# VectorE's order inside an expert turn: weight splits ahead of the up unit's sums, token selection in five pieces

## What was changed

Within a pair, VectorE now does: the gate unit's sums, the split for the pair's first unit, the low part of the product of the pair before (`rest(f - 1)`), the split for the pair's second unit, then the up unit's sums and the product. Before, the second split came behind the up unit's sums and product, and the low part of the product behind that. The last pair's low part follows after the loop. The selection is made one token tile at a time in pairs f = 1 to 5. TensorE's wait before the gate unit of pair f is on the sums of the gate and up units of pair f - 2 instead of that pair's low part, as the PSUM banks come free with the sums. ScalarE loads its table for SiLU by an instruction ahead of the first turn.

```diff
                     if f >= 2:
-                        pe.wait_ge(sem["sglu_v"], it * GF + (f - 1))
+                        pe.wait_ge(sem["sums_v"], it * (2 * GF) + (2 * f - 2))
...
+            table("silu_and_others")
             split_turn(0, -1)
             turned(0)
             turn(0)
...
-            def select(e, it):
-
-                cp(KC[0:TT, :].rearrange("p (i o) -> p i o", o=1), expert(KEY[0:TT, :, :], e), "kc_v")
-                dve.wait_ge(sem["kc_v"], it + 1)
-                for i in range(NT):
-                    dve.tensor_scalar(SelG[0:TT, i, :], cn("slots", slice(0, TT)), KC[0:TT, i:i + 1], None, ALU.is_equal)
...
+            def select(e, it, i):
+
+                if i == 0:
+                    cp(KC[0:TT, :].rearrange("p (i o) -> p i o", o=1), expert(KEY[0:TT, :, :], e), "kc_v")
+                    dve.wait_ge(sem["kc_v"], it + 1)
+                dve.tensor_scalar(SelG[0:TT, i, :], cn("slots", slice(0, TT)), KC[0:TT, i:i + 1], None, ALU.is_equal)
+                if i == NT - 1:
...
+                def rest(f):
+                    dve.wait_ge(sem["sahi_a"], it * GF + (f + 1))
+                    tt(AG[:, f, 1, :], AFG[:, f % 2, :], AG[:, f, 0, :].bitcast(F32), ALU.subtract, "sglu_v")
+
                 for f in range(GF):
                     af, sg = AFG[:, f % 2, :], SGG[:, f % 2, :]
                     dve.wait_ge(sem["unit_done"], it * EU + (base + 2 * f + 1))
                     both(sg, f % 2, "sums_v")
                     split_turn(it, 2 * f)
+                    if f:
+                        rest(f - 1)
+                    split_turn(it, 2 * f + 1)
                     dve.wait_ge(sem["unit_done"], it * EU + (base + 2 * f + 2))
                     both(af, 2 + f % 2, "sums_v")
                     dve.wait_ge(sem["sums_v"], it * (2 * GF) + (2 * f + 2))
                     dve.wait_ge(sem["ssilu_a"], it * GF + (f + 1))
                     tt(af, af, sg, ALU.mult, "saf_v")
-                    split_turn(it, 2 * f + 1)
-                    dve.wait_ge(sem["sahi_a"], it * GF + (f + 1))
-                    tt(AG[:, f, 1, :], af, AG[:, f, 0, :].bitcast(F32), ALU.subtract, "sglu_v")
...
-                    if f == 4:
-                        select(e1, it + 1)
+                    if 1 <= f <= NT:
+                        select(e1, it + 1, f - 1)
...
+                rest(GF - 1)
...
+            for i in range(NT):
+                select(0, 0, i)
```

More of the change, by code:

```diff
@@ L2296, in expert @@
                 return ap[:, :, e:e + 1] if isinstance(e, int) else ap[:, :, bass.ds(e, 1)]
-            def select(e, it):
-                cp(KC[0:TT, :].rearrange("p (i o) -> p i o", o=1), expert(KEY[0:TT, :, :], e), "kc_v")
-                dve.wait_ge(sem["kc_v"], it + 1)
-                for i in range(NT):
-                    dve.tensor_scalar(SelG[0:TT, i, :], cn("slots", slice(0, TT)), KC[0:TT, i:i + 1], None, ALU.is_equal)
[L2304 to L2309, removed]
+            def select(e, it, i):
[4 more added lines that the diff above has]
+                if i == NT - 1:
+                    g = GH[0:TT, :, e, :] if isinstance(e, int) else \
+                        GH[0:TT, :, bass.ds(e, 1), :].rearrange("p i o w -> p i (o w)")
+                    cp(GE[0:TT, :, 0:2], g.bitcast(F32), "selg_v")
+                    if isinstance(it, int) and it == 0:
+                        addresses()
+                    dve.tensor_scalar(expert(KEY[0:TT, :, :], e), expert(KEY[0:TT, :, :], e), float(-CAP), None, ALU.add)
             def slots(it):
@@ L2364, in _ @@
             final = dve.value_load(NI[0:1, 0:1], min_val=EXPERTS - 1, max_val=EXPERTS * ROUNDS - 1)
-            select(0, 0)
+            for i in range(NT):
+                select(0, 0, i)
             slots(0)
```

## The computation

```python
def _moe(h, w_router, b_router, w_g, w_u, w_d):
    logits = (h @ w_router).astype(jnp.float32) + b_router.astype(jnp.float32)
    probs = jax.nn.softmax(logits, axis=-1)
    topv, topi = lax.top_k(probs, TOP_K)
    topv = topv / jnp.sum(topv, axis=-1, keepdims=True)
    gates = jnp.sum(jax.nn.one_hot(topi, N_EXPERTS, dtype=jnp.float32) * topv[..., None], axis=-2)
    y = jnp.zeros(h.shape, jnp.float32)
    for e in range(N_EXPERTS):
        y = y + gates[..., e:e + 1] * _swiglu(h, w_g[e], w_u[e], w_d[e]).astype(jnp.float32)
    return y.astype(h.dtype)
...
def _swiglu(h, wg, wu, wd):
    return (jax.nn.silu(h @ wg) * (h @ wu)) @ wd
```

## Where the time went without the edit

| | before |
|---|---|
| median time of 3 runs | 2109.68 us |
| profiled execution, its own time | 2111.83 us |
| span of its profile | 2110.1 us |
| TensorE matmul busy | 1886.1 us (89%) |
| VectorE busy | 1192.0 us (56%) |
| ScalarE busy | 874.6 us (41%) |
| granted TensorE clock, mean | 0.937 |
| mean DMA rate | 129 GB/s |

### Profiler output for the unedited kernel

The page is one execution under the profiler, slowest core; times in us unless marked ns, Lnnn a source line. Parts: engine busy times, 40 slices in busy tenths (PEclk is TensorE's granted clock), DMA queues, the critical chain, the costliest instruction groups (busy, mean ns, idle before and its releaser), DMA issues.

```text
span 2110.1 us, 35352 instructions
## 1 busy us (share of the span) xinstructions
PE 1886.1 (89%) x14245; PEld 1796.3 (85%) x14245; DVE 1192.0 (56%) x1787; ACT 874.6 (41%) x1305; POOL 186.5 (9%) x226
## 2 busy tenths in 40 slices
PE   4999999877999999969999897877999999999983
PEld 4988987776999999969889787767999999999983
DVE  3765444366333333346654344566787788788872
ACT  5542133614322222155321335244565555555542
POOL 2022200002000000010321000000000000000020
PEclk9999998798999999989999888988999999999995
DMA  4211021014933233222111210235777777778773
GB/s 147 82 51 42 21 72 55 26 64 166 373 94 105 74 96 108 76 55 83 41 41 31 72 45 26 64 109 157 249 265 231 235 262 244 242 248 260 226 219 86
DMA packets 74993, 271.20 MB, mean 129 GB/s; under 512 B 13728, under 2 KB 16176, under 8 KB 72832
## 3 DMA queue, kind: packets, MB, share of 16 engines
q1 hardware_dynamic: 63328, 219.77, 32.9%
q0 software_dynamic: 11552, 49.81, 7.1%
HBM read 234.22 MB, written 35.32 MB: 128 GB/s over the span
## 4 chain that ended last, share of the span: by engine, by line
PE 73%; DVE 14%; ACT 7%; issue 4%; DMA 2%; POOL 1%; DVEq 0%; POOLq 0%; SPq 0%; ACTq 0%
PE ps L633 71%; DVE sb_w_lo L2292 4%; DVE sb_s L1652 2%; ACT sb_s L1165 2%; DVE sb_s L1660 1%; DVE sb_afg L2328 1%; ACT sb_w_hi L1153 1%; ACT L1165 1%; DVE sb_h_lo L1652 1%; DVE sb_w_lo L1643 1%; PE ps L1093 1%; DMA sb_w_raw<-in_wd 1%; PE ps L750 1%; ACT sb_ga L1165 1%; POOL sb_y L491 0%
## 5 line engine op out<-in xcount | busy, mean ns | idle before, releaser
L633 PE MATMUL ps<-sb_h_hi,sb_w_hi 128*128 128x260 f32 x1952 | 578.7, 296 | 31.4 <-DVE sb_h_lo L1652 25.8
L633 PE MATMUL ps<-sb_h_hi,sb_w_lo 128*128 128x260 f32 x1952 | 563.2, 289 | 0.0
L633 PE MATMUL ps<-sb_h_lo,sb_w_hi 128*128 128x260 f32 x1952 | 562.5, 288 | 0.0
L633 PEld LDWEIGHTS ps<-sb_h_hi,sb_w_hi 128*128 128x128 f32 x1952 | 381.0, 195 | 46.6 <-issue 28.3
L1153 ACT ACTIVATE sb_w_hi<-sb_w_raw 128x1024 fp32r<-128x1024 f32 (+2 forms) x144 | 153.9, 1070 | 602.0 <-PE ps L633 601.9
L633 PE MATMUL ps<-sb_hg,sb_w_hi 128*128 128x320 f32 x1408 | 377.9, 353 | 15.3 <-DVE sb_w_lo L2292 8.5
L633 PEld LDWEIGHTS ps<-sb_h_lo,sb_w_hi 128*128 128x128 f32 x1952 | 380.7, 195 | 3.3 <-issue 3.1
L1582 ACT ACTIVATE sb_w_hi<-sb_w_raw 128x1024 fp32r<-128x1024 f32 (+1 forms) x241 | 276.1, 1146 | 251.3 <-PE ps L633 236.5
L633 PEld LDWEIGHTS ps<-sb_h_hi,sb_w_lo 128*128 128x128 f32 x1952 | 380.0, 195 | 0.0
L1643 DVE TENSOR_TENSOR sb_w_lo<-sb_w_raw,sb_w_hi 128x1024 fp32r<-128x1024 f32 (+2 forms) x144 | 181.6, 1262 | 324.6 <-ACT sb_w_hi L1153 324.6
L633 PE MATMUL ps<-sb_hg,sb_w_lo 128*128 128x160 f32 x1408 | 331.9, 236 | 0.0
(11 more groups left out here) (260 smaller groups left out, 2384.5 us busy)
## 6 DMA issues: line engine op xcount, KB each, us to landing
sb_w_raw<-in_wgu SPq DMA_DIRECT2D x223, 512.0 KB, 4.0
sb_w_raw<-in_wd SPq DMA_DIRECT2D x80, 704.0 KB, 6.8
sb_w_raw<-in_wz SPq DMA_DIRECT2D x62, 512.0 KB, 3.5
rows_y<-sb_s POOLq DMA_DIRECT2D x16, 1280.0 KB, 29.7
sb_w_raw<-in_wo SPq DMA_DIRECT2D x16, 384.0 KB, 3.1
rows_y<-sb_x POOLq DMA_DIRECT2D x16, 320.0 KB, 5.5
sb_x<-in_xT SPq DMA_DIRECT2D x8, 260.0 KB, 5.5
rows_h<-sb_rows POOLq DMA_DIRECT2D x5, 416.0 KB, 5.2
```

The lines of the kernel that those rows point to most:

```text
L633: return pe.matmul(out, lhsT, rhs, start=start, stop=stop, skip_group_check=True)
```

## Forecast, written ahead of the run

TensorE was taken to bound the expert turns, stopping for low weights; nine ordinary pairs at 0.3 us and about 1 us for the selection pair give some 3.7 us a turn, 30 us over eight: 2080 us, between 2070 and 2100.

## On the chip

New time over old: 0.9932, so faster.

The kernel after takes 2098.07 us (median of 5 runs, 2095.40 to 2099.58) against 2113.50 us of the kernel before, timed beside it (5 runs, 2106.89 to 2115.64). The ratio is 0.9932 with a 95% interval of 0.9912 to 0.9951: 0.68% faster, about 14 us.

What follows compares the result with a forecast made beforehand.

Steps and rivals of the forecast that it cites:

- The cause of the gain: Expert turns: VectorE begins the next up unit's split only after sums and product, so its weights come roughly 0.3 us late.
- So nearly all pairs should run at TensorE's pace: Expert turns: with the earlier split, VectorE's work per pair stays near 3.8 to 4.0 us, below TensorE's 4.12.
- done 2.9 us after the gate unit's sums begin, needed at 4.1: Moved split in a pair: starts about 1.8 us after the gate sums begin, ends at 2.9, ahead of need at 4.1.
- the forecast of 3.7: Expert turns: some 3.7 us a turn given back, or 30 us over eight turns.
- the down units do not change: Down units of the expert turns: claimed unchanged, like the other layers and the transposes.
- nine ordinary pairs at 0.3 us: Ordinary pairs of an expert turn: nine of them give back 0.3 us each.
- about 1 us for the selection: Pair holding the selection: gives back about 1 us more a turn once its comparisons are spread.
- The 34.8 us: TensorE's stops for unwritten low weights over eight expert turns: 24.3 + 10.5 us, about 4.4 us a turn.
- The rival of the prediction: Faster pairs make TensorE wait for weights from memory, DMA already 70 to 82% busy: 2125 us; slower had chance 0.05.
- VectorE, "without slack": Expert pairs: VectorE, now without slack, delays every first split: 2125 us; slower had chance 0.05.

## Review

### Why the prediction had the way right and the size twice too large

The prediction was 2080 us, 30 us less than before, with a range of 2070 to 2100. The kernel takes 2098.07 us: inside the range at its upper end, and faster as forecast, but by about 14 us, half of what was forecast. That the range holds it is luck in part: the prediction names neither of the two waits below.

**The cause of the gain was right.** The prediction said that VectorE began the up unit's split only behind the sums and the product, and so finished it about 0.3 us late. After the change, TensorE's waits for low parts fell from 34.8 to 14.3 us, and an ordinary pair, which took 4.3 to 4.5 us, takes 4.12 us, the pace of two undelayed units. With the selection spread but the old order kept, the kernel was about 5 us faster (ratio 0.9976); with the new order but the selection in one piece, about 9 us (0.9957); both together about 14 (0.9932).

**The step that failed: "So nearly all pairs should run at TensorE's pace".** The prediction placed the up unit's split, now the second of a pair, by VectorE's own durations alone (done 2.9 us after the gate unit's sums begin, needed at 4.1) and did not ask whether its input was there, nor what would now stand behind it.

- The split needs the high part, which ScalarE writes. In the fourth pair ScalarE first moved the previous turn's output rows for 2.11 us and wrote the high part only then. VectorE stood idle for 1.22 us meanwhile, in every turn but the first: 8.6 us, in 7 places. The fourth and fifth pairs took 9.36 us where two undelayed ones take 8.24. With ScalarE's rows put behind the SiLU of the third and the fourth pair, half in each, that wait vanished, a turn fell from 74.00 to 72.88 us and the kernel took 2089.66 us (ratio 0.9890). This is the main cause of the missing gain: 1.12 us a turn, of the 1.9 by which the forecast of 3.7 missed the measured 1.82.
- In the last pair the two splits are of 128x1408 and take 1.61 us each. Both now stood ahead of the up sums, so the product and its low part, which the first down unit waits for, came later, and that down unit stopped for 0.49 us at its eleventh tile. From the gate sums to the down unit's sums it took 5.96 instead of 5.52 us. With that one pair put back in the old order, besides the rows in halves, it took 5.47 us, and the kernel 2084.56 us (ratio 0.9877). This is 0.44 to 0.48 us a turn. The prediction had said that the down units do not change; their own time did not (23.25 us on either side), but the way into the first one did.

**One term was too large.** The prediction gave 3.7 us a turn to come back. Over the first ten pairs, the sum of the lengths was 47.05 us before and is 43.68 us with ScalarE's rows in halves, where every pair is at TensorE's pace: 3.37 us. It had counted nine ordinary pairs at 0.3 us, 2.7 in all, and about 1 us for the selection. The ordinary ones gave 1.81: the first three had lost only 0.17 us each, and the seventh nothing. The selection pair and the one behind it gave 9.81 - 8.25 = 1.56. The 34.8 us that the prediction started from add the waits of TensorE's matmuls (10.5) and of its weight loads (24.3), and the two tell partly of the same stops, as at the longest stop of a middle turn before the change:

```profile
1619.82 0.19 PEld L633 LDWEIGHTS ps<-sb_hg,sb_w_hi 128*128 128x128 f32 x1 [1.07 <-DVE sb_w_lo L2292]
1619.83 0.41 PE L633 MATMUL ps<-sb_hg,sb_w_hi 128*128 128x320 f32 x1 [0.89 <-DVE sb_w_lo L2292]
```

Besides, 2.0 of the 34.8 us are a single stop of the last turn, behind weights that were late from memory. The pair lengths put the loss that the new order and the spread selection could give back at about 3.4 us times eight turns, 27 us.

**The sum, as measured.** 3.37 came back in a turn, less 1.11 lost to ScalarE's rows and 0.44 in the last pair: 1.82 us, which is 75.82 - 74.00. Six middle turns make 10.9 us; the first turn, which has no rows to move, became 2.46 us shorter and the last 0.47: 13.9 us, against about 14 in the times.

**The rival of the prediction, that memory would become the limit, held for the middle turns not at all:** with ScalarE's rows in halves TensorE took the weights 4% faster than before the change (75.82 / 72.88 = 1.04), and of the first ten pairs none was left above TensorE's own pace. It has a share in the last turn only, told of below. VectorE, "without slack", did not delay every first split either: it ended an ordinary pair 0.28 us ahead of the next unit.

The Trainium skill, Perfetto Trace Analysis, Optimizing Scalar/DVE Operations, has the advice that where Scalar or Vector is not saturated but causes bubbles on other engines, breaking up instructions may let work finish sooner. No run here broke up an instruction. What they show is next to it: ScalarE was busy 42% of the span, two instructions of it with 2.11 us in one place cost 1.12 us a turn, and moved apart, 1.10 us behind the SiLU of each of two pairs, they cost nothing.

### What to carry to other kernels

Before an instruction is moved ahead on its engine, look in the producer's trace for the instruction it waits for: a long, unhurried piece of work that happens to stand in front of it there becomes the new limit, and moving it out of the way of the write that others wait for can be worth almost as much as the change itself (8 us beside 14 here). In a loop whose steps are alike, look at the last step on its own: what follows it is another consumer, with another deadline. And take the size of a recoverable loss from the start-to-start length of the steps against an undisturbed one, not from a sum of wait lines of two units of one engine.

### What the runs showed of the hardware

In the last turn, the weights' transfers run beside the collection of the output rows, which no middle turn has; that this makes the weights late was not tested. As profiled, this turn, from its first gate sums to its last down sums, took 76.86 us after the change, where a middle turn needs 74.00 - 2.06 = 71.94; before, it took 77.33 where a middle turn needs 73.76. Two stretches of the kernel after (window, its length, then busy us of TensorE, its weight loads, VectorE, ScalarE and GpSimd, then the granted clock, the DMA engines' busy share and GB/s), and ScalarE's wait for weights between 2005 and 2038 us:

```profile
2010.00:2020.00 10.00, 9.69 (x83) 9.51 (x83) 6.11 (x12) 5.37 (x11) 0.00 (x0) 1.00 1.02 274
2020.00:2030.00 10.00, 8.14 (x39) 7.96 (x39) 6.20 (x9) 4.14 (x3) 0.00 (x0) 0.66 1.02 277
```

```profile
ACT sb_w_hi L1582 <- DMA sb_w_raw<-in_wd: 6.5, 4, 3.1
```

The DMA engines are full at about 275 GB/s, high parts come late by up to 3.1 us, and TensorE stops once, for 1.86 us. The granted clock, 1.00 up to there, is 0.66 in that stretch: it fell to the lower of the two levels of 1.2 and 2.4 GHz (0.5 and 1.0) behind the stop, as two microseconds of it show:

```profile
2021.00:2022.00 1.00, 0.00 (x0) 0.00 (x0) 1.00 (x2) 0.76 (x1) 0.00 (x0) 1.00 1.04 297
2025.00:2026.00 1.00, 1.00 (x6) 1.00 (x6) 0.00 (x0) 0.00 (x0) 0.00 (x0) 0.50 1.05 307
```

So in the profiled runs this turn kept only 0.47 of the 1.8 us. All six profiled kernels have one such stop in this turn. In three the clock fell to 0.50 behind it: before the change (a stop of 1.99 us), after it (1.86) and with the selection alone (2.63); the turn was then 3.57, 4.92 and 4.19 us over a middle one. In the other three it stayed at 1.00: with the new order alone (1.79), with the rows in halves (0.98) and with the last pair in the old order as well (1.54); the turn was then only 1.78, 1.02 and 1.53 us over. Where the clock stayed, the stop alone makes the excess; where it fell, 1.6 to 3.1 us came on top. Why it fell behind one stop and not behind another of nearly the same length stays open.

The load of ScalarE's table for SiLU took 1.28 us wherever it stood. Before, it stood ahead of the first turn's first SiLU; after, it ran while ScalarE had nothing to do but wait. The first pair of that turn took 4.49 us before and 4.51 us after, so no gain from it shows there. The Trainium skill, ScalarE: Activation LUTs, What ACT_TABLE_LOAD costs, gives about 1283 ns for the load itself, and the trace agrees.
